# Recurrence in blocks of 104 tokens with a bitwise mask, a later third piece of scores, and an earlier first weight split

### What does this kernel compute?

```python
def hgrn2_block(S, q, k, v, logf):
    b = jnp.cumsum(logf, axis=1)
    causal = jnp.tril(jnp.ones((T, T), dtype=bool))
    decay = jnp.where(causal, jnp.exp(jnp.minimum(b[:, :, None] - b[:, None, :], 0.0)), 0.0)
    A = jnp.einsum('bthk,bshk,btshk->bhts', q, k, decay)
    o = jnp.einsum('bhts,bshv->bthv', A, v) + jnp.einsum('bthk,bhkv->bthv', q * jnp.exp(b), S)
    S_new = S * jnp.exp(b[:, -1])[..., None] + jnp.einsum('bshk,bshv->bhkv', k * jnp.exp(b[:, -1:] - b), v)
    return S_new, o
# attention: scores of each query block against its keys, top-k by an indexer, softmax with ALiBi, values
# ffn_step: layer_norm(ALPHA * h + 0.5 * (silu(h @ wg) * (h @ wu)) @ wd)
```

### What was edited?

The prompt part of the recurrence is cut into 10 blocks of 104 tokens instead of 13 of 80; the 32 sample tokens stay one block. The causal mask, once an array of ones and zeros in floating point, is multiplied by -1 into an array of integers, so that each entry is all ones or all zeros, and one bitwise AND replaces a clamp and a multiplication. The selector `to_head` becomes one array read at four offsets. The third piece of scores of unit n + 2 is issued after the turn of unit n instead of right after the second piece. In the first stage ScalarE splits the first weights before it copies out the third tile of tokens, and no longer after the cast of the first activations.

```diff
-RB = 80
+RB = 104
 NRB = LP // RB
...
-        for t in range(3):
+        for t in range(2):
             ld.copy_low(act, t)
+        f.plain_split(act, 0)
+        ld.copy_low(act, 2)
         act.wait_ge(ld.y_done[0], 3)
         f.plain_heads(act, 0, [0])
-        f.plain_split(act, 0)
         act.wait_ge(ld.y_done[1], 3)
...
             dve.wait_ge(self.cst, 5)
+            dve.tensor_scalar(self.causal[:].bitcast(I32), self.causal[:], -1.0, None, ALU.mult).then_inc(self.mask_done, 1)
...
-        dst = self.att[0:w, n % 2, 0:BH * w]
-        dve.tensor_scalar(dst, self.ps_ao[0:w, 0:BH * w], 1e30, -1e30, ALU.min, ALU.max).then_inc(self.bounded, 1)
-        dve.wait_ge(self.bounded, n + 1)
-        dve.tensor_tensor(self.by_head(dst), self.by_head(dst),
-                          self.causal[0:w, 0:w].unsqueeze(1).broadcast_to([w, BH, w]), ALU.mult).then_inc(self.att_done, 1)
+        scores, dst = self.ps_ao[0:w, 0:BH * w].bitcast(I32), self.att[0:w, n % 2, 0:BH * w].bitcast(I32)
+        mask = self.causal[0:w, 0:w].bitcast(I32).unsqueeze(1).broadcast_to([w, BH, w])
+        dve.tensor_tensor(self.by_head(dst), self.by_head(scores), mask, ALU.bitwise_and).then_inc(self.att_done, 1)
...
-        to_head, of_head, of_head_set = sb("to_head", [P, BH, P]), sb("of_head", [P, BH, P], F32R), sb("of_head_set", [P, P])
+        to_head, of_head, of_head_set = sb("to_head", [P, P + 96]), sb("of_head", [P, BH, P], F32R), sb("of_head_set", [P, P])
...
-                    pool.memset(to_head[:, h, 32 * h:32 * h + 32], 1.0 / DK).then_inc(cst, 1)
+                    if h == 0:
+                        pool.memset(to_head[:, 96:P], 1.0 / DK).then_inc(cst, 1)
+                    else:
+                        pool.memset(of_head_set[32 * h:32 * h + 32, :], 0.0).then_inc(cst, 1)
...
-                def scores(n):
+                def scores(n, chosen):
...
-                    if h == 0:
+                    if h == 0 and 0 in chosen:
...
                     for i, (k0, w) in enumerate(pieces(keys)):
+                        if i not in chosen:
+                            continue
...
                     elif what == "S":
-                        scores(n)
+                        scores(n, (0, 1) if n >= LOOK else (0, 1, 2))
                     elif what == "T":
                         turn(n)
+                        if n + LOOK < len(units):
+                            scores(n + LOOK, (2,))
...
-                            pe.matmul(ps_n[i][:, 0:w], to_head[:, n, :], sq[:, i, 0:w], start=n == 0, stop=n == BH - 1).then_inc(r_mm, 1)
+                            pe.matmul(ps_n[i][:, 0:w], to_head[:, 96 - 32 * n:96 - 32 * n + P], sq[:, i, 0:w], start=n == 0, stop=n == BH - 1).then_inc(r_mm, 1)
```

More of the change, by code:

```diff
@@ L1372, in __init__ @@
         sem = lambda n: c.sem(f"rc_{n}")
-        self.lb_in, self.cst = sem("lb_in"), sem("cst")
+        self.lb_in, self.cst, self.mask_done = sem("lb_in"), sem("cst"), sem("mask")
         self.diff_done, self.sig_done, self.ln_done, self.rest_done, self.d, self.scanned, self.grown, self.scaled, self.g_done = (
@@ L1496, in __init__ @@
             sem(n) for n in ("turn", "rk", "rv", "amm", "att"))
-        self.out_mm, self.out_done, self.st_mm, self.sum_done, self.st_done, self.bounded = (
-            sem(n) for n in ("omm", "out", "smm", "sum", "state", "bounded"))
+        self.out_mm, self.out_done, self.st_mm, self.sum_done, self.st_done = (
+            sem(n) for n in ("omm", "out", "smm", "sum", "state"))
     def span(self, m):
```

### What does the profiler show before the change?

One profiled execution on the slowest core, in us unless ns is written; L12 is line 12 of the kernel. 1 busy time (PEld: TensorE's weight loads), 2 busy tenths in 40 slices (PEclk: granted clock), 3 DMA queues, 4 the chain that ended last, 5 costly groups with the idle time before them and its releaser, 6 DMA issues. The chain is left out here.

```text
span 2578.6 us, 51631 instructions
## 1 busy us (share of the span) xinstructions
PE 2510.2 (97%) x18876; PEld 2465.5 (96%) x18876; DVE 1513.7 (59%) x3455; ACT 968.3 (38%) x1957; POOL 739.3 (29%) x540
## 2 busy tenths in 40 slices
PE   8999999999999999999999998999999999999997
PEld 8999999999989999999988987999999999999997
DVE  5444444444463899999736664556754444444446
ACT  5333333333344653222425664113633333333334
POOL 3433333333320112122211321221143333333333
PEclk9999999999999999999989999999999999999999
DMA  3111111111122112222230002431011111111112
GB/s 118 50 49 49 49 49 49 49 49 47 45 76 68 30 34 67 90 95 91 93 103 3 10 1 93 136 93 41 17 50 49 48 45 45 45 46 47 49 49 101
DMA packets 150365, 149.37 MB, mean 58 GB/s; under 512 B 20784, under 2 KB 137104, under 8 KB 150240
## 3 DMA queue, kind: packets, MB, share of 16 engines
q1 hardware_dynamic: 146784, 134.48, 16.9%
q10 hardware_dynamic: 3456, 13.17, 1.3%
HBM read 123.82 MB, written 23.79 MB: 57 GB/s over the span
## 5 line engine op out<-in xcount | busy, mean ns | idle before, releaser
L624 PE MATMUL ffn_ps<-ffn_xh,ffn_wh 128*128 128x268 f32 x2240 | 640.0, 286 | 0.0
L625 PE MATMUL ffn_ps<-ffn_xl,ffn_wh 128*128 128x268 f32 x2240 | 639.8, 286 | 0.0
L626 PE MATMUL ffn_ps<-ffn_xh,ffn_wl 128*128 128x268 f32 x2240 | 639.7, 286 | 0.0
L460 POOL TENSOR_TENSOR ffn_wl<-ffn_raw,ffn_wh 128x512 fp32r<-128x512 f32 x240 | 304.4, 1290 | 508.1 <-ACT ffn_wh L456 508.1
L624 PEld LDWEIGHTS ffn_ps<-ffn_xh,ffn_wh 128*128 128x128 f32 x2240 | 422.0, 188 | 0.0
L625 PEld LDWEIGHTS ffn_ps<-ffn_xl,ffn_wh 128*128 128x128 f32 x2240 | 421.4, 188 | 0.0
L626 PEld LDWEIGHTS ffn_ps<-ffn_xh,ffn_wl 128*128 128x128 f32 x2240 | 421.2, 188 | 0.0
L72 PE MATMUL ffn_ps<-ffn_hid_hi,ffn_wh 128*128 128x268 f32 x1408 | 404.4, 287 | 2.3 <-DVE y L740 1.8
L73 PE MATMUL ffn_ps<-ffn_hid_lo,ffn_wh 128*128 128x268 f32 x1408 | 403.7, 287 | 0.0
L74 PE MATMUL ffn_ps<-ffn_hid_hi,ffn_wl 128*128 128x268 f32 x1408 | 401.7, 285 | 0.0
L744 DVE TENSOR_TENSOR y<-y,ffn_ps 128x268 f32<-128x268 f32 x640 | 265.8, 431 | 141.0 <-PE ffn_ps L74 140.7
(11 more groups left out here) (364 smaller groups left out, 4515.5 us busy)
## 6 DMA issues: line engine op xcount, KB each, us to landing
ffn_raw<-in_ffn_wu SPq DMA_DIRECT2D x22, 1024.0 KB, 5.3
ffn_raw_dn<-in_ffn_wd SPq DMA_DIRECT2D x22, 1024.0 KB, 4.9
ffn_raw<-in_ffn_wg SPq DMA_DIRECT2D x20, 1024.0 KB, 5.2
ixp_raw<-in_w_in SPq DMA_DIRECT2D x39, 512.0 KB, 3.7
spill<-y ACTq DMA_DIRECT2D x24, 536.0 KB, 2.7
mo_sig<-spill SPq DMA_DIRECT2D x64, 134.0 KB, 3.2
y_spill<-y SPq DMA_DIRECT2D x4, 1072.0 KB, 5.5
y<-y_spill SPq DMA_DIRECT2D x4, 1072.0 KB, 9.7
```

The source lines that it names most:

```text
L460: pool.tensor_tensor(self.operand(self.w_lo, idx, idx >= 14), self.source(idx), self.operand(self.w_hi, idx, idx >= 14).bitcast(F32), ALU. ...
L624: pe.matmul(out, hi[:, k, :], x_hi[:, k, :], start=k == 0 and o in (0, 1, 2), stop=False, skip_group_check=True)
L625: pe.matmul(out, hi[:, k, :], x_lo[:, k, :], start=False, stop=False, skip_group_check=True)
L626: mm = pe.matmul(out, lo[:, k, :], x_hi[:, k, :], start=False, stop=k == 3, skip_group_check=True)
```

### How fast was the old version?

| | before |
|---|---|
| median of 3 runs | 2582.22 us (2580.04 to 2584.85) |
| the profiled execution | 2580.39 us, span 2578.6 us |
| TensorE matmul busy | 2510.2 us (97%) |
| VectorE busy | 1513.7 us (59%) |
| ScalarE busy | 968.3 us (38%) |
| GpSimd busy | 739.3 us (29%) |
| in 1380 to 1420 and 1420 to 1460 us, TensorE busy | 37.78 and 39.37 us of 40 |
| there, VectorE and ScalarE busy | 25.76, 19.65 and 26.81, 24.43 us |
| there, distance of an update's start to the next group's (1372.38 to 1373.19) | 0.81 us |

### Did it help?

The edit saved 0.52% of the run time.

The changed kernel took 2568.72 us (2567.44 to 2569.66, 5 runs) against 2582.3 us: 13.6 us less, ratio 0.9948, 95% interval 0.9937 to 0.9959. The forecast was 2569.5 us.

A forecast was written before the change was run, and what follows sets the result against it. TensorE, busy 97% of the span, was taken to bound the kernel. 2582 us less 10 for blocks, 3 for the third piece and 0.5 for the start, plus 1 given back, made about 2569.5 us, between 2563 and 2576.

The forecast's parts named there:

- The larger blocks: Prompt recurrence on TensorE: ten blocks of 104 tokens replace thirteen of 80, 51 us becoming 41 us, 10 us less.
- what was given back: Attention's short units: fifteen fewer groups of recurrence work no longer fill them, where TensorE already idles; 1 us added.
- the third piece: Last attention block: issued behind the turn, it loses most of its 4.4 us wait for VectorE's peak; 3 us less.
- the start: First stage: weights split sooner, TensorE's first product waits for VectorE's activation rest instead of GpSimd's weight rest; 0.5 us less.
- TensorE's price of a block: Prompt recurrence: transposes, updates and reads keep their price, only scores grow, 0.53 to 0.69 us; block 3.9 to 4.1 us.
- That all 10 us reach the end: Middle stage: TensorE is busy 38 to 39 of 40 us, so instructions taken off shorten the time; 10 us less.

### Why the total was right while its terms were not

The time was forecast to 0.8 us, but that closeness is luck: the terms were off on both sides and cancelled. The larger blocks, net of what was given back, were put at 9 us and gained 4.0; the third piece was put at 3 us and gained 5.6; the start was put at 0.5 us and gained 1.2 in the trace.

**What made the kernel faster.** TensorE, busy 97% of the span, limits most of the kernel, and two parts of the change took work or waits off it; each was undone alone. The third piece of scores behind the turn is worth 5.6 us (2574.36 us without it, 2568.72 us with it). The blocks of 104 tokens are worth 4.0 us as they stand (2572.67 us with blocks of 80). The earlier weight split adds 1.2 us by the trace; its time, 2570.84 us without it, overlaps. The mask adds nothing that can be measured (2566.95 us with the old one, at a ratio of 0.9957 to the kernel before, where the changed kernel has 0.9948). The three differences of time, 5.6, 4.0 and 2.1 us, sum to 11.7 of the 13.6 us; where the rest comes from is not shown.

**TensorE's price of a block: right.** The forecast took transposes, updates and reads as set by 128 columns of one operand or the other, and let only the scores grow. Reads kept 0.11 us per instruction with 104 moving columns, scores went from 0.070 to 0.086 us. On the reads, the Trainium skill, "TensorE: Matmul & The Clock Gate", Part 2, says that loading the stationary operand takes time by its column count and not by its rows; this case's trace agrees, since the reads with 80 and with 104 rows of values loaded, both 128 columns wide, start at the same distance.

**That all 10 us reach the end: the failed step.** The forecast let the 10 us that ten larger blocks save on TensorE shorten the kernel by as much, and gave back only 1 us for groups of the recurrence that no longer fill the attention's short units. The larger blocks gained 4.0 us, so 6 us were lost, and the give-back was mis-sized. The busy rows on which the forecast rests begin at 1380 us; in the first 75 us of the stage, from 1336 us on, TensorE of the kernel before was busy 70.09 of 75.11 us, and waited in part for VectorE and ScalarE. There, at the same mean clock of 0.94, 553 TensorE instructions with blocks of 80 took 72.05 us, and 488 with blocks of 104 took 70.83 us: 5.0 us of busy time less made the stretch 1.2 us shorter, and TensorE's waits grew by 3.6 us. With blocks of 104, 5.6 us of them are waits for attention steps of VectorE and ScalarE: the peaks, copies of probabilities, and an output copy that holds up a turn. Behind that stretch TensorE is the limit, and there the smaller work came through: 131.73 us became 125.59 us. Thin filling alone does not explain the loss: with blocks of 80 and 496 instructions, the same 62.14 us of busy time at the same clock took 68.58 us, and a kernel with blocks of 80 and only its first part thinned took 2573.5 us, against 2572.7 us. What the larger blocks add to it was not taken apart.

Denser filling brings the gain back. With the same groups placed earlier, over 48% of the attention's steps instead of 62%, the early stretch held 548 instructions in 71.75 us, the later one shrank to 120.97 us, and the kernel took 2560.7 and in a repeat 2562.6 us. Against blocks of 80 with as dense a filling, 2572.7 us, that is the gain of 10 us or more which the forecast had counted for the blocks. Split by the traces of kernels at nearly equal clock (0.94 and 0.99 to 1.00), the stage up to the last attention block took 203.8 us with blocks of 80, 198.0 us with blocks of 104 and the thin filling, and 192.7 us with blocks of 104 and the denser one: 5.7 us from the blocks as they were placed, and 5.3 us from placing them densely.

**The clock: not in the forecast.** The mean granted clock over all runs was 0.9916 before, 0.9896 after, 0.9924 with blocks of 80 and 0.9928 and 0.9910 with the recurrence over 48%. One minus this mean, times the span, is an estimate of what the time at the half level costs where TensorE works without a break: 27 us after and 20 us with blocks of 80, so that up to 7 us of the blocks' gain went into the clock. The Trainium skill, the same page, Terms, prices it alike: throttled time, times one minus the clock's share. The trace agrees where TensorE sets the pace, as the reads start every 0.21 us at the lower level and every 0.11 us at the higher. In the profiled runs the stage up to the last attention block took 202.4 us in the changed kernel, and 198.0 us with the same blocks at the higher clock, so 4.3 us. The split above leaves 5.7 us for the blocks where the times show 4.0 us; the lower clock of the changed kernel has the sign for that difference and is large enough. Which arrangement lowers the clock stays open. In the profile after, it lay at its half level for 17 us behind a wait of 1.39 us; the kernel with the old place of the third piece had the same wait (1.38 us) and no such stretch behind it; thinning the first part with blocks of 80 left the clock at 0.993 (2573.5 us), and filling more densely with blocks of 80 lowered it to 0.989 (2579.3 us).

**The third piece: right mechanism, too small.** The forecast took off most of the 4.4 us that TensorE waited for VectorE's peaks ahead of the third pieces, 3 us. With the pieces put back, the kernel took 5.6 us more. In the stretch of the last attention block, 49.67 us with the old place and 43.78 us with the new one, TensorE's waits account for 4.1 us and the lost overlap of matmuls ahead of each wait for 1.3 us. The wait that the profile shows begins where the last matmul ends, 0.32 us after its start, while its neighbour would have started after 0.16 us.

**The start: right mechanism, too small.** With the weights split sooner, TensorE's first product was to wait for VectorE's rest of the activations instead of GpSimd's rest of the weights, and it did. The wait shrank from 4.35 to 3.12 us, 1.2 us instead of 0.5.

### What carries over to other kernels?

Price a removed instruction in each stretch by whether its engine sets the pace there: where TensorE was 93% busy, 5.0 us of its work taken away made the stretch only 1.2 us shorter with the larger blocks and 3.5 us with the smaller ones. After cutting such work, spread what is left again, to the density it had. And read the price of a short wait in a stream of matmuls from the distance of the starts, not from the wait alone.

### What did the runs show of the hardware?

The granted clock is not the same from run to run of one kernel: it moved between 0.986 and 0.992 in ten runs of the kernel with blocks of 80 over 48%, and the time with it, from 2586.45 to 2572.35 us. Kernels that differ only in the order of TensorE's instructions had mean clocks up to 0.0035 apart (0.9924 with blocks of 80 over 62%, 0.9889 over 48%), by estimate 9 us of the span. I had counted neither.
